# Output projection of a hybrid layer: four-byte products in place of three rounded ones

**Trace summary.** The page is one execution under the profiler, slowest core; times in us unless marked ns, Lnnn a source line. Parts: engine busy times, 40 slices in busy tenths (PEclk is TensorE's granted clock), DMA queues, the critical chain, the costliest instruction groups (busy, mean ns, idle before and its releaser), DMA issues.

```text
span 234.3 us, 3796 instructions; the slowest of 8 cores (228.6 to 234.3 us)
## 1 busy us (share of the span) xinstructions
PE 214.8 (92%) x1381; PEld 189.4 (81%) x1381; DVE 158.2 (68%) x315; ACT 108.8 (46%) x210; POOL 151.0 (64%) x144
## 2 busy tenths in 40 slices
PE   7989999999998786888989999999998949999994
PEld 5779999997788766787978899898778739999773
DVE  2299997566599999939999999933339595231122
ACT  5574593145755566283437528663363203340200
POOL 0379749496277899879997748967539999400020
PEclk9998888999999999999999999999999997999999
DMA  5999793334324352842336443339499992020002
GB/s 131 239 313 275 247 261 94 50 71 103 91 67 91 67 106 69 195 93 88 95 92 135 134 115 112 95 95 255 106 282 282 255 351 101 3 90 0 3 0 90
DMA packets 17298, 31.28 MB, mean 134 GB/s; under 512 B 2432, under 2 KB 9728, under 8 KB 17024
## 3 DMA queue, kind: packets, MB, share of 16 engines
q1 hardware_dynamic: 17136, 31.04, 48.4%
q10 hardware_dynamic: 144, 0.00, 0.0%
HBM read 30.51 MB, written 0.52 MB: 132 GB/s over the span
## 4 chain that ended last, share of the span: by engine, by line
PE 63%; POOL 15%; DVE 11%; DMA 5%; issue 2%; ACT 2%; SPq 1%; DVEq 0%; POOLq 0%; ACTq 0%
PE ps L410 14%; PE ps L412 13%; PE ps L411 13%; PE ps L736 6%; POOL own_lo L1356 6%; POOL rk L1381 5%; DMA x_raw<-in_xT 3%; PE ps L631 3%; PE ps L717 2%; PE ps L798 2%; PE ps L701 2%; DVE relus L1154 2%; PE ps L646 2%; POOL nl L1386 2%; POOL nl L1395 2%
## 5 line engine op out<-in xcount | busy, mean ns | idle before, releaser
L1356 POOL TENSOR_TENSOR own_lo<-raw,own_hi 128x384 fp32r<-128x384 f32 (+2 forms) x40 | 51.4, 1296 | 21.0 <-ACT own_hi L885 20.6
L1154 DVE TENSOR_SCALAR_CACHE_REDUCE relus<-scores,cand 128x1024 uint8<-128x1024 f32 x32 | 40.6, 1269 | 0.0
L885 ACT ACTIVATE own_hi<-raw 128x384 fp32r<-128x384 f32 (+2 forms) x40 | 22.9, 578 | 29.8 <-DMA raw<-in_w_own 22.0
L410 PE MATMUL ps<-wa_hi,hT_hi 128*128 128x468 f32 x64 | 25.4, 397 | 1.7 <-DVE hT_lo L1095 1.0
L410 PE MATMUL ps<-own_hi,hT_hi 128*128 128x384 f32 (+3 forms) x48 | 18.7, 389 | 8.0 <-POOL own_lo L1356 7.3
L411 PE MATMUL ps<-wa_lo,hT_hi 128*128 128x468 f32 x64 | 25.1, 391 | 0.0
L412 PE MATMUL ps<-wa_hi,hT_lo 128*128 128x468 f32 x64 | 25.0, 391 | 0.0
L410 PE MATMUL ps<-wg_hi,hT_hi 128*128 128x288 f32 x64 | 19.4, 303 | 0.3
L410 PE MATMUL ps<-wv_hi,hT_hi 128*128 128x288 f32 x64 | 18.9, 296 | 0.5 <-PE ps L412 0.3
L1451 POOL TENSOR_TENSOR wo_lo<-wo_raw,wo_hi 128x1024 fp32r<-128x1024 f32 x8 | 18.9, 2360 | 0.7
L412 PE MATMUL ps<-wg_hi,hT_lo 128*128 128x288 f32 x64 | 18.9, 295 | 0.0
(11 more groups left out here) (243 smaller groups left out, 565.4 us busy)
## 6 DMA issues: line engine op xcount, KB each, us to landing
raw<-in_w_own SPq DMA_DIRECT2D x16, 256.0 KB, 3.0
wo_raw<-in_w_out SPq DMA_DIRECT2D x8, 512.0 KB, 7.6
x_raw<-in_xT SPq DMA_DIRECT2D x14, 256.0 KB, 6.9
xu_first<-in_x SPq DMA_DIRECT2D x8, 256.0 KB, 5.7
raw<-in_w_a SPq DMA_DIRECT2D x8, 234.0 KB, 5.8
raw<-in_w_own SPq DMA_DIRECT2D x8, 224.0 KB, 3.4
raw<-in_w_own SPq DMA_DIRECT2D x8, 192.0 KB, 2.7
raw<-in_w_gv SPq DMA_DIRECT2D x8, 192.0 KB, 2.4
```

What stands on the lines that cost most here:

```text
L410: mm(out, a_hi, b_hi, start=start, stop=False, **more)
L885: run(own_hi[m % RING][:, 0:own_width(m)], raw[:, i % RAW, 0:own_width(m)], ACT.Copy).then_inc(own_rounded, 1)
L1154: link(vec.tensor_scalar(out=seen[:, 0:S], in0=scores[:, :], scalar1=threshold, scalar2=None, op0=op, op1=ALU.add, accum_out=cnt[:, :]))
L1356: gp.tensor_tensor(own_lo[m % RING][:, 0:width], raw[:, own_at(m) % RAW, 0:width], own_hi[m % RING][:, 0:width].bitcast(F32), ALU.subtract ...
```

**Timings so far.**

| what | value |
|---|---|
| time, median of 3 runs | 234.14 us (233.76 to 234.69) |
| time of the profiled execution | 236.0 us |
| its span on the slowest core (core 6) | 234.3 us |
| spans of the cores 0 to 7 | 228.6, 233.3, 231.1, 230.8, 231.9, 231.9, 234.3, 231.3 us |
| busy share of PE / DVE / ACT / POOL, core 6 | 92% / 68% / 46% / 64% |
| POOL, split of the weights: L1450 x8, L1451 x8 | 8.5 and 18.9 us, from 174.2 to 202.0 us |
| PE waiting for DVE's copy of probabilities (L1255), cores 0 to 7 | 3.4, 4.4, 3.4, 3.4, 3.4, 5.0, 4.2, 3.4 us, two waits each |
| eight records of a state step (L736) at full clock | 1.47 us |

**Reference program.**

```
ya = sparse_attention(q, k, v, iq, ik, iw).reshape(B, S, ATT_WIDTH) * silu(az)   # 384 columns
yb = pool_mixer(pu, pool_w, pool_scale) * silu(pz)                               # 256 columns
yc = rms_norm(gla_chunked(...), gla_out_gain) * silu(gz)                         # 384 columns
y = concatenate([ya, yb, yc], axis=-1) @ w_out                                   # 1024 x 1024, float32
return x + y
```

**Modification.** The output projection multiplies the float32 mix by the float32 weights directly, one product for each chunk and half. The weights stay where they are loaded, so GpSimd no longer splits them. The attention part is taken from `mix` as it stands; the turned parts are copied once from PSUM by ScalarE, and neither is split by ScalarE and VectorE.

```diff
-        place([("wo_hi", [P, K, D], F32R, 0), ("wo_lo", [P, K, D], F32R, K * D * 4),
+        place([("wo", [P, K, D], F32, K * D * 4),
...
             for k in range(K):
-                sp.dma_start(wo_raw[:, k, :], d["w_out"][:, k, :]).then_inc(wo_in[k], 16)
+                sp.dma_start(wo[:, k, :], d["w_out"][:, k, :]).then_inc(wo_in[k], 16)
...
                 for k in range(first, end):
-                    pe.wait_ge(wo_ready, k + 1)
-                    m_hi, m_lo = (mixa_hi, mixa_lo) if k < PAIRS else (mixT_hi, mixT_lo)
-                    last = three(bank[2 + half], m_hi[:, k, :], m_lo[:, k, :], wo_hi[:, k, cols], wo_lo[:, k, cols],
-                                 k == 0, k == K - 1)
+                    pe.wait_ge(wo_in[k], 16)
+                    turned = mix[:, tiles(k)] if k < PAIRS else mixT[:, k, :]
+                    last = mm(bank[2 + half], turned, wo[:, k, cols], start=(k == 0), stop=(k == K - 1))
                 return last
...
-            pe.wait_ge(mixa_kept, PAIRS)
+            pe.wait_ge(mix_a, PAIRS)
             out(0, 3, 0)
...
-            def round_mix_a(p):
-                act.wait_ge(mix_a, p + 1)
-                run(mixa_hi[:, p, :], mix[:, tiles(p)], ACT.Copy).then_inc(mixa_rounded, 1)
...
             act.wait_ge(mixT_made, 1)
-            run(flat(mixT_hi[:, 3:5, :]), bank[1][:, 0:2 * P], ACT.Copy).then_inc(mixT_rounded, 1)
-            round_mix_a(2)
+            run(flat(mixT[:, 3:5, :]), bank[1][:, 0:2 * P], ACT.Copy).then_inc(mixT_kept, 1)
...
-            def rest_of_heads(p):
-                dve.wait_ge(mixa_rounded, p + 1)
-                vec.tensor_tensor(mixa_lo[:, p, :], mix[:, tiles(p)], mixa_hi[:, p, :].bitcast(F32), ALU.subtract).then_inc(mixa_kept, 1)
...
-            def rest_of_mix(n, first, end, at):
-
-                dve.wait_ge(mixT_rounded, n)
-                vec.tensor_tensor(flat(mixT_lo[:, first:end, :]), bank[at][:, 0:(end - first) * P],
-                                  flat(mixT_hi[:, first:end, :]).bitcast(F32), ALU.subtract).then_inc(mixT_kept, 1)
...
-            for k in range(K):
-                pool.wait_ge(wo_in[k], 16)
-                link(gp.tensor_scalar(wo_hi[:, k, :], wo_raw[:, k, :], 1.0, 1.0, ALU.mult, ALU.mult))
-                gp.tensor_tensor(wo_lo[:, k, :], wo_raw[:, k, :], wo_hi[:, k, :].bitcast(F32), ALU.subtract).then_inc(wo_ready, 1)
             pool.wait_ge(o_squared, 1)
```

More of the change, by code:

```diff
@@ L207, in program @@
         place([("ksq_late", [P, T // 2, AW], F32, XS + 5120), ("sp_r", [P, T, GKW], F32, XS + 18432)])
-        place([("wo_hi", [P, K, D], F32R, 0), ("wo_lo", [P, K, D], F32R, K * D * 4),
+        place([("wo", [P, K, D], F32, K * D * 4),
                ("xu_last", [P, 2, XW], F32, HTO),
-               ("prob_odd", [P, 2, S], F32, W1 + 4096), ("mixa_lo", [P, PAIRS, P], F32R, W1 + 16384),
+               ("prob_odd", [P, 2, S], F32, W1 + 4096),
                ("w_gv", [P, K, GVW], F32, W2), ("gv_own", [P, GVW], F32, W2 + 12288), ("osq", [P, GH, GV], F32, W2 + 13824),
                ("kv", [P, 2, 2, GV], F32, W2 + 15360),
-               ("mix", [P, D], F32, RW), ("mixa_hi", [P, PAIRS, P], F32R, RW + 4096), ("probT", [P, 2, T, P], F32, OWN_AT),
+               ("mix", [P, D], F32, RW), ("probT", [P, 2, T, P], F32, OWN_AT),
                ("xu_mid", [P, 2, XW], F32, XS), ("prob", [P, 2, S], F32, XS + 4096), ("xu_first", [P, 4, XW], F32, XS + 12288),
                ("ut", [P, K, GH, GP], F32, NL + 4096)])
-        place([("wo_raw", [P, K, D], F32, K * D * 4), ("mixT_hi", [P, K, P], F32R, XS + 4096), ("mixT_lo", [P, K, P], F32R, XS + 8192),
+        place([("mixT", [P, K, P], F32, XS + 4096),
                ("x_own", [P, D], F32, XS + 12288), ("outb", [P, D], F32, XS + 16384)])
@@ L223, in program @@
          iq_tok, ksq, ksq_late, sp_r, gate, xu_first, xu_mid, xu_last, ed, qs, ks, kd7, wpd, band, eb, enb,
-         ed7, pg_tok, u_halo, pooledT, att, qkT, kv, state, probT, wo_hi, wo_lo, wo_raw, mix, mixT_hi, mixT_lo, x_own,
-         outb, ut, w_gv, gv_own, osq, prob, prob_odd, mixa_hi, mixa_lo) = (
+         ed7, pg_tok, u_halo, pooledT, att, qkT, kv, state, probT, wo, mix, mixT, x_own,
+         outb, ut, w_gv, gv_own, osq, prob, prob_odd) = (
             v_[n] for n in (
@@ L229, in program @@
                 "gate xu_first xu_mid xu_last ed qs ks kd7 wpd band eb enb ed7 pg_tok u_halo pooledT att "
-                "qkT kv state probT wo_hi wo_lo wo_raw mix mixT_hi mixT_lo x_own outb ut w_gv gv_own osq prob prob_odd mixa_hi mixa_lo").split())
+                "qkT kv state probT wo mix mixT x_own outb ut w_gv gv_own osq prob prob_odd").split())
         xu = [xu_first[:, i, :] for i in range(4)] + [xu_mid[:, i, :] for i in range(2)] + [xu_last[:, i, :] for i in range(2)]
@@ L294, in program @@
                              "probT_dve", "gate_shared", "pv_made", "mix_a"))
-        max_merged, mixa_rounded, mixa_kept = (sem(n) for n in ("max_merged", "mixa_rounded", "mixa_kept"))
-        wo_ready, mixT_made, mixT_rounded, mixT_kept, out_made, out_added = (
-            sem(n) for n in ("wo_ready", "mixT_made", "mixT_rounded", "mixT_kept", "out_made", "out_added"))
+        max_merged = sem("max_merged")
+        mixT_made, mixT_kept, out_made, out_added = (sem(n) for n in ("mixT_made", "mixT_kept", "out_made", "out_added"))
         act_done, dve_done, pool_done = sem("act_done"), sem("dve_done"), sem("pool_done")
@@ L1040, in _ @@
             keep_probs(2)
-            round_mix_a(0)
             exponents(4)
@@ L1045, in _ @@
             keep_probs(4)
-            round_mix_a(1)
             act.wait_ge(u_made, STEPS)
@@ L1071, in _ @@
             act.wait_ge(mixT_made, 2)
-            run(flat(mixT_hi[:, 5:8, :]), bank[1][:, 0:3 * P], ACT.Copy).then_inc(mixT_rounded, 1)
+            run(flat(mixT[:, 5:8, :]), bank[1][:, 0:3 * P], ACT.Copy).then_inc(mixT_kept, 1)
         @block.vector
@@ L1290, in _ @@
             keep_probs(3)
-            rest_of_heads(0)
             mix_heads(1)
@@ L1295, in _ @@
             keep_probs(5)
-            rest_of_heads(1)
             dve.wait_ge(u_made, STEPS)
@@ L1299, in _ @@
                 keep_state(c)
-            def rest_of_mix(n, first, end, at):
-                dve.wait_ge(mixT_rounded, n)
-                vec.tensor_tensor(flat(mixT_lo[:, first:end, :]), bank[at][:, 0:(end - first) * P],
-                                  flat(mixT_hi[:, first:end, :]).bitcast(F32), ALU.subtract).then_inc(mixT_kept, 1)
-            rest_of_mix(1, 3, 5, 1)
             mix_heads(2)
-            rest_of_heads(2)
             dve.wait_ge(s0_kept, 1)
@@ L1325, in _ @@
             last.then_inc(mix_c, 1)
-            rest_of_mix(2, 5, 8, 1)
             dve.wait_ge(res_in, 16)
```

**Estimate beforehand.** TensorE was taken to set the end, almost gapless from 193 to 231 us on the slowest core. Products +2.7, waits -1.1 and -2.6, clock -1.4 gave -2.4 us; forecast 231.9 us, range 230.3 to 234.3.

**After the run.** Faster: a run takes 1.4% less time than it did.

The change made the kernel faster: the ratio of the time to that of the kernel before is 0.9861 (95% interval 0.9831 to 0.9891), 230.8 us (median of 4 runs, 230.5 to 231.4) against 234.0 us.

The account below looks back on a forecast made before the run.

Parts of the forecast that it names:

- operations on two SBUF tiles: VectorE beside GpSimd's split: small operations take up to 1.94 and 2.48 us, not 0.16, delaying the copies TensorE needs.
- The price of the products: Output projection on TensorE: sixteen four-byte products at 0.87 us replace three rounded ones at 0.70 us together, 2.7 us more.
- The sum: Slowest core: 2.7 us for products, less 1.1 and 2.6 for waits and 1.4 for clock, gives -2.4 us.
- The waits: TensorE before the copied probabilities: first wait of 1.09 us goes, some 0.5 of 3.10 us stays; saves 1.1 and 2.6.
- The clock: TensorE after the second wait: no fall to half clock, eight products 1.47 not 2.49 us; worth 1.4 us with transposes.
- The strongest case against it: Clock falls elsewhere, say in new products, and second wait has another cause close behind: 235.4 us; chance of slower 0.08.

**Why the prediction was right in its direction and its mechanism, and 1.1 us too high.**

**The main cause.** The kernel became faster because GpSimd no longer splits the output weights while VectorE prepares the softmax. With the split put back into the changed kernel, its result unused, the kernel took 234.4 us in place of 230.8 us. The kernel before with the split left out, its three rounded products all reading one chunk that ScalarE rounds (so that the other chunks and the rests of the weights are left out), took 228.6 us in place of 234.0 us, and TensorE's waits for the copied probabilities fell from 3.4 to 5.0 us to 0.5 us on all eight cores. The split took 27 us on GpSimd, which was on nobody's path for its results. It cost time through VectorE's operations that read SBUF only: the small ones on the largest logits and the gate, 0.16 and 0.29 us alone, took 1.94 and 2.48 us beside it. They stood ahead of the copy for which TensorE waited.

How that looks in the trace of the kernel before, core 6: the operation behind the one on the largest logits, first beside an idle GpSimd and then beside the split, and GpSimd's timeline (start us, duration us):

```profile
168.94 0.17 DVE L1240 TENSOR_SCALAR nmx<-nmx 128x2 f32<-128x2 f32 x1
...
191.59 0.99 DVE L1240 TENSOR_SCALAR nmx<-nmx 128x2 f32<-128x2 f32 x1
```

```profile
189.19 2.35 POOL L1451 TENSOR_TENSOR wo_lo<-wo_raw,wo_hi 128x1024 fp32r<-128x1024 f32 x1
191.51 1.05 POOL L1450 TENSOR_SCALAR wo_hi<-wo_raw 128x1024 fp32r<-128x1024 f32 x1
```

VectorE's operation on the largest logits ran from 189.62 to 191.56 us and ended with GpSimd's subtraction (191.54); the next ran from 191.59 to 192.58 us, 0.99 in place of 0.17 us, and ended with GpSimd's rounding (192.56). The prediction named only operations on two SBUF tiles; this one reads one, and made some 0.8 us of the 3.1 us wait. An operation that ends when another engine's ends, whatever its own size, was held and not slow. The Trainium skill, page "SBUF — State Buffer", section "SBUF: two separate sides", says that VectorE and GpSimd share a pair of ports by an exclusive lock, held for a whole instruction, which concerns VectorE operations in a two-port mode, or with two SBUF inputs where GpSimd's operation reads SBUF. The trace agrees: in both pairs the ends fall together within 0.02 us. In which mode the second operation ran, no run here shows.

**The price of the products.** The prediction put the four-byte products at 2.7 us more, 16 times 0.17 us. Each product did take 0.87 us in the chain on average, as estimated from products of 192 columns. The output stage as a whole became longer by 2.3 us (16.9 against 14.6 us), and the kernel before without the split was 2.3 us shorter on a mean core than the changed one. The term was 0.4 us too large, for two reasons. The sum counted the old product at its steady 0.23 us, while in the chain the first product of a later group took 0.27 or 0.43 us; so the products alone became 2.6 us dearer (13.95 against 11.4 us). And the turns and the attention products that stand between them took 2.9 in place of 3.2 us, which was not in the sum; why they did is not shown.

**The waits.** It expected TensorE's first wait for the copied probabilities to go and 0.5 us of the second to stay. The profile after shows just that, 0.5 us in all eight cores, where the two waits together were 3.4 to 5.0 us. On a core that had lost no clock this roughly paid for the products and no more: core 0 had 228.6 us before and 228.6 us after, with its last product ended 0.3 us earlier and the add and stores behind it that much longer.

**The clock.** It expected the clock not to fall after the waits, worth 1.4 us on the slowest core. There four transposes and eight records behind the second wait took 1.11 and 2.49 us at half clock, and 0.66 and 1.47 us after the change, 1.5 us less. None of the 32 cores of the changed kernel's runs had a low mean clock, against 78 of 112 before. With the second wait filled by products that nothing reads, in the kernel before, 3 of 48 cores were low and the mean span of a core fell by 0.9 us at the same lateness of the copy. So the tie to TensorE standing idle is shown; its share in the time is not resolved, as that ratio was 0.998 with an interval from 0.995 to 1.001.

**The step that was off.** The time was forecast at 231.9 us and came out at 230.8 us. The sum was made on one core, the slowest of one profile, and carried over to the time. As a sum for that core it was nearly right: from its turn of probabilities near 174 us to its last product, core 6 took 56.9 us before and 53.9 us after, 3.0 us less where 2.4 us was forecast. But its whole span fell by 5.8 us, from 234.3 to 228.5 us. The other 2.7 us were lost ahead of that turn: it began at 174.21 us before and at 171.54 us after, and on the fastest core of the profile before, core 0, at 170.80 us. Stretch of TensorE from 20 to 35 us, kernel before, core 6 and then core 0 (the granted clock is the third figure from the end):

```profile
20.00:35.00 15.00, 15.00 (x64) 13.69 (x63) 15.00 (x17) 9.97 (x16) 9.94 (x9) 0.81 0.91 264
```

```profile
20.00:35.00 15.00, 15.00 (x72) 13.21 (x71) 15.00 (x16) 9.83 (x16) 10.66 (x11) 1.00 0.90 253
```

Cores 4 to 7 ran there at a clock of 0.81 to 0.84, far ahead of the change, and no core did in the profile after. So the 234.3 us were partly another loss.

That 234.3 us nevertheless stood close to the time of the kernel before, 234.0 us, was luck. A time is 1.6 to 1.7 us more than the span of the slowest core (236.0 against 234.3 us in that execution, 230.8 against 229.1 us on average after), and over the runs the slowest core took 232.4 us on average; so a core 1.9 us slower than that made up for the missing 1.6 us.

What sets the time is the spread of eight cores, each with its own luck in how the split met the softmax. Over the runs the mean span of a core fell from 230.8 to 228.5 us, by 2.3 us, about the fall that was forecast; the distance from the mean to the slowest core fell from 1.6 to 0.7 us as well, another 0.9 us, and that was not in the sum. That the mean fell as forecast is partly luck too: the products cost 0.4 us less, and most cores had less to win back than core 6.

**The strongest case against it**, that the clock would fall in the new products and the second wait had another cause close behind, did not come: from 165 us to the last product every core ran at full clock, and 0.5 us of the wait was left.

**What to carry to other kernels.**

GpSimd work whose result is in time can still be on the critical path, if it reads SBUF while VectorE does small SBUF-only operations that others wait for; look for VectorE operations that take many times their usual duration and end together with one of GpSimd's. Moving such work is no cure by itself: begun 13 to 17 us later it held up the four operations on the state of the linear attention and made the kernel 1.4% slower. One can look for a stretch where VectorE reads PSUM or nothing waits (not tried here), or remove the work and weigh that against what replaces it (here 2.3 us of products, where the split had cost 0.022 x 234 = 5.1 us). With cores that share nothing, a loss that varies from core to core shows in the time by its worst case, so removing it can bring more than its mean (here 3.2 us of time for 2.3 us of mean span). And a sum made on the slowest core of one profile should first be freed of what that core lost elsewhere.

**What the runs showed of the hardware.**

- A VectorE operation on 128x2 elements of SBUF can be held for what is left of a GpSimd subtraction of 2.36 us: it took 1.94 us against 0.16 us, and 2.23 us where it began 0.13 us behind the subtraction. One that reads a single SBUF tile was held by a GpSimd rounding, 0.99 against 0.17 us, where no gap lay between GpSimd's operations; where a gap of 0.09 us let it begin first, it took 0.17 us. Operations of VectorE with an operand in PSUM were not held: adding the mask and copying the turned probabilities (128x512 each) took 0.69 us beside the split and without it.
- Half clock of TensorE does not follow strictly from the length of a wait. In the kernel before, waits of 3.07 us (3.10 on core 6) were followed by half clock on cores 1, 3, 4 and 6 and not on 0, 5 and 7; on core 2 a wait of 1.90 us was followed by it. With the split begun 13 to 17 us later, a wait of 3.6 us was followed by it on all eight.
- A four-byte product of 512 columns took 0.86 us in an unbroken group (6.88 us for eight), three rounded ones 0.70 us.
